# The order in which a mixture of experts works through sizes of 64, 96 and 128 slots

**Trace summary.** How to read it: one execution, slowest core, us unless ns; L and a number is a source line. 1 busy time by engine, 2 the same in 40 slices (tenths; PEclk the granted TensorE clock), 3 DMA queues, 4 the chain that set the end, 5 groups by cost and what they waited for, 6 DMA issues and landing times.

```text
span 1730.4 us, 44881 instructions
## 1 busy us (share of the span) xinstructions
PE 1646.3 (95%) x19428; PEld 1396.2 (81%) x19428; DVE 521.8 (30%) x1278; ACT 466.3 (27%) x930; POOL 194.5 (11%) x263
## 2 busy tenths in 40 slices
PE   7999999999999999999999899998989999898997
PEld 4899988798777678898979697896969789696754
DVE  7766785655357754100000000000000000000000
ACT  5245655533423432111111211121111111111111
POOL 0022000003331033101010000010010001001000
PEclk9999999999999999999999999999999999999999
DMA  5064233114437229899999999999999999999996
GB/s 231 19 217 120 81 124 104 43 62 134 138 114 278 83 96 398 316 380 389 407 399 402 407 407 392 408 404 395 406 406 397 396 404 399 391 400 409 389 360 262
DMA packets 99385, 500.42 MB, mean 289 GB/s; under 512 B 15198, under 2 KB 32694, under 8 KB 48496
## 3 DMA queue, kind: packets, MB, share of 16 engines
q1 hardware_dynamic: 84288, 458.39, 67.3%
q0 software_dynamic: 14768, 38.71, 8.1%
q10 hardware_dynamic: 144, 0.55, 0.1%
HBM read 485.61 MB, written 22.73 MB: 294 GB/s over the span
## 4 chain that ended last, share of the span: by engine, by line
PE 72%; DMA 19%; DVE 4%; SPq 2%; issue 1%; ACT 1%; POOL 0%; DVEq 0%; POOLq 0%; ACTq 0%
PE bank L1325 19%; DMA ring<-in_w_exp 16%; PE bank L1323 11%; PE bank L805 7%; PE bank L1320 6%; PE bank L705 5%; PE bank L860 5%; PE bank L732 3%; PE bank L1317 2%; SPq L625 2%; PE bank L1124 2%; PE bank L1379 1%; PE bank L873 1%; DMA slab<-in_w_tok 1%; PE bank L894 1%
## 5 line engine op out<-in xcount | busy, mean ns | idle before, releaser
L1323 PE MATMUL bank<-ring,slab 128*32 128x384 f32 x5760 | 639.0, 489 | 15.5 <-DMA ring<-in_w_exp 14.6
L1325 PE MATMUL bank<-ring,slab 128*32 128x128 f32 x5760 | 646.6, 274 | 0.6 <-issue 0.6
L1325 PEld LDWEIGHTS bank<-ring,slab 128*32 128x32 f32 x5760 | 624.8, 110 | 2.0 <-issue 1.3
L2599 DVE TENSOR_SCALAR slab<-bank 128x384 f32<-128x384 f32 (+2 forms) x64 | 33.0, 516 | 930.9 <-PE bank L1325 588.9
L1320 PE MATMUL bank<-ring,slab 128*64 128x256 f32 x2112 | 247.3, 387 | 33.0 <-DMA ring<-in_w_exp 32.2
L1323 PEld LDWEIGHTS bank<-ring,slab 128*32 128x32 f32 x5760 | 226.6, 109 | 25.8 <-DMA ring<-in_w_exp 17.2
L1320 PEld LDWEIGHTS bank<-ring,slab 128*64 128x64 f32 x2112 | 148.2, 139 | 121.5 <-DMA ring<-in_w_exp 44.2
L2752 POOL DMA_INDIRECT out_y<-slab,small x32 | 46.3, 1446 | 925.9 <-ACT slab L1845 587.2
L805 PE MATMUL bank<-ring_rounded 128*128 128x260 f32 x768 | 147.7, 291 | 0.0
L1825 ACT ACTIVATE slab<-bank 128x384 f32<-128x384 f32 (+2 forms) x64 | 29.3, 458 | 438.9 <-PE bank L1325 310.1
L805 PEld LDWEIGHTS bank<-ring_rounded 128*128 128x128 f32 x768 | 117.8, 188 | 14.0 <-issue 11.9
(11 more groups left out here) (545 smaller groups left out, 2134.3 us busy)
## 6 DMA issues: line engine op xcount, KB each, us to landing
ring<-in_w_exp SPq DMA_DIRECT2D x384, 1024.0 KB, 26.7
ring<-in_w_blk SPq DMA_DIRECT2D x40, 512.0 KB, 3.4
slab<-in_w_tok SPq DMA_DIRECT2D x4, 1304.0 KB
ring<-in_w SPq DMA_DIRECT2D x8, 512.0 KB, 3.5
ring<-in_w_out SPq DMA_DIRECT2D x2, 2048.0 KB, 15.4
xn<-in_xT SPq DMA_DIRECT2D x4, 520.0 KB, 5.0
ring<-in_k_cmp SPq DMA_DIRECT2D x32, 64.0 KB, 3.4
ring<-in_k_cmp POOLq DMA_DIRECT2D x32, 64.0 KB, 2.7
```

What stands on the lines that cost most here:

```text
L1323: mm(bank[32 * g:32 * g + 32, c, 0:384], rows(32 * g, 32), w[:, 0:384], start=first, stop=last)
L1325: r = mm(bank[96:128, c, P * g:P * (g + 1)], rows(32 * g, 32), w[:, 384:512], start=first and g == 0, stop=last and g == 2)
```

**Timings so far.**

- time, median of 3 runs: 1731.35 us (1731.32 to 1734.31)
- profiled execution: 1732.08 us, span 1730.4 us
- TensorE matmul busy: 1646.3 us (95%)
- VectorE, ScalarE, GpSimd busy: 30%, 27%, 11%
- DMA queue of the weights (q1): 458.39 MB of 500.42 MB, 67.3% of 16 engines' span
- expert weights: 384 transfers of 1024 KB, median 26.7 us from issue to landing
- chain that ended last: PE 72%, DMA 19% (16% expert weights into the ring)
- matmuls that turn the slot lists (L1299): 0.31 us for two on the chain, at 711 us
- TensorE waiting for expert weights from 700 us on: 32.2 us at 64 slots (33 times), 14.6 us at 96 slots (11 times)

**Computes.**

```python
gu = t_pad[tok] @ w_up[e] + b_up[e]          # 1024 -> 2048
a = jnp.minimum(gu[:, :D_FF], SWIGLU_LIMIT)
u = jnp.clip(gu[:, D_FF:], -SWIGLU_LIMIT, SWIGLU_LIMIT)
y = ((u + 1.0) * a * jax.nn.sigmoid(SWIGLU_ALPHA * a)) @ w_down[e] + b_down[e]
out = out.at[slot_tok].add(y * g[:, None])   # g: the row's gate for this expert
```

**Modification.** The constant `CAP` becomes another order of the same sizes: both orders have twenty places of 96 slots, eleven of 64 and one of 128. Before: 96, 96, nine times (96, 64, 96), 128, 64, 64. After: 96, 96, four times 64, 128, three times (64, 64, six times 96), 64. The loops of SyncE, ScalarE and VectorE are written out, and the matmuls that turn the slot lists go by runs of equal places: nine for tokens and nine for gates, where there were four and four.

```diff
-GROUP = (MID, FEW, MID)
-GROUPS = 9
-WIDE_AT = 2 + len(GROUP) * GROUPS
-CAP = (MID, MID) + GROUP * GROUPS + (P, FEW, FEW)
+CAP = (MID, MID) + 4 * (FEW,) + (P,) + 3 * (2 * (FEW,) + 6 * (MID,)) + (FEW,)
+RUNS = []
+for place in range(2, NE):
+    if CAP[place] == CAP[place - 1] and RUNS:
+        RUNS[-1] = (RUNS[-1][0], place + 1)
+    else:
+        RUNS.append((place, place + 1))
...
-            with sp.Fori(0, GROUPS) as t:
-                for i in range(3):
-                    expert(3 * t + (2 + i), 3 * t + (1 + i))
-            for n in range(WIDE_AT, NE):
+            for n in range(2, NE):
                 expert(n, n - 1)
...
-                    mm(bank[:, 0, to][:, WIDE_AT:WIDE_AT + 1], spread[P][x], e[:, WIDE_AT:WIDE_AT + 1], start=True, stop=True)
-                    mm(bank[0:MID, 0, to][:, 2:WIDE_AT], spread[MID][x], e[:, 2:WIDE_AT], start=True, stop=True)
-                    mm(bank[0:FEW, 0, to][:, 3:WIDE_AT:3], spread[FEW][x], e[:, 3:WIDE_AT:3], start=True, stop=True)
-                    mm(bank[0:FEW, 0, to][:, WIDE_AT + 1:NE], spread[FEW][x], e[:, WIDE_AT + 1:NE], start=True, stop=True)
+                    for a, b in RUNS:
+                        mm(bank[0:CAP[a], 0, to][:, a:b], spread[CAP[a]][x], e[:, a:b], start=True, stop=True)
...
-            with act.Fori(0, GROUPS - 1) as t:
-                for i in range(3):
-                    block_of(3 * t + (2 + i), i, GROUP[i], (GROUP + GROUP)[i + 1])
-            for n in range(WIDE_AT - 3, NE):
+            for n in range(2, NE):
                 block_of(n, role_of(n), CAP[n], CAP[n + 1] if n + 1 < NE else None)
...
-            with dve.Fori(0, GROUPS) as t:
-                for i in range(3):
-                    block_of(3 * t + (2 + i), i, GROUP[i], True)
-            for n in range(WIDE_AT, NE):
+            for n in range(2, NE):
                 block_of(n, role_of(n), CAP[n], n + 1 < NE)
```

**Forecast.** The prediction took weight transfers to bound the experts' stage. From 1731.3 us it subtracted 2 for the gap and 2 for the end and added 1 for small matmuls, giving 1728.3 us, range 1721 to 1733 us.

**After the run.** Change in run time: +0.28%.

| | before | after |
|---|---|---|
| time, median of 19 runs each | 1731.78 us (1729.01 to 1734.80) | 1735.48 us (1729.07 to 1747.12) |
| ratio of after to before | | 1.0028, 95% interval 1.0015 to 1.0040 |
| profiled execution | 1732.08 us, span 1730.4 us | 1733.57 us, span 1731.8 us |
| TensorE waiting for expert weights from 690 us on (64 slots + 96 slots) | 32.2 + 14.6 us, 44 times | 38.8 + 8.2 us, 59 times |

By the ratio the changed kernel is slower by about 0.28%, or 4.9 us (0.15 to 0.40%); the two medians differ by 3.7 us. The two profiled executions differ by only 1.5 us, so the whole of the difference can't be read from their spans; stages are compared instead.

A forecast was written before the change was run, and what follows sets the result against it.

The forecast's parts named there:

- The price of the ten more matmuls: Turning the slot lists: ten more small matmuls at 0.15 us each would add about 1 us.
- That the weight transfers set the pace: Experts' stage, from near 690 us: DMA engines full (share 1.02, 401 GB/s), TensorE busy 90.34 of 95 us.
- That the gap at the 128-slot expert would go: Third expert from the end: transfer gap (share 0.91) closes behind four small experts, gaining 1.5 or 2.7 us; 2 taken.
- That the uneven end would shrink: Last microseconds, share 0.07, about one engine of sixteen delivering: gain nothing or some 4 us; 2 taken.
- That the loops' branches are hidden: Loops of the experts' stage: their branches are hidden behind the queue, with no term in the sum.
- The way to a slower time that was named: Four small experts leave TensorE waiting, its clock falls, transfers stall behind the 128-slot expert: near 1737 us; slower, chance 0.16.

**Why the prediction was wrong.**

The prediction expected 1728.3 us, 3 us faster than before; the kernel became slower by 0.28%, or 4.9 us. Some 4 us of the difference are two gains that did not come, and 2 to 4 us a price that was put too low. The main cause is the set of small matmuls that turn the slot lists at about 710 us, ahead of the second expert's products: the new order has nine runs of places and so nine matmuls for each of the two lists instead of four, and their stationary size, the number of weight columns, alternates. In the trace of the changed kernel they and what follows up to the end of the second expert's up products take 31.27 us instead of 26.46 us. Put alone into the old kernel, with its old order and loops, such matmuls made it 0.32% slower (interval 0.16 to 0.49%), though a part of that goes with a lower mean clock of its executions, 0.9877 against 0.9905. With ten matmuls that cover the same places instead of eighteen, the changed kernel was 0.16% faster than the old one (0.01 to 0.31%).

- **The price of the ten more matmuls**, put at 0.15 us each and 1 us in all (ten times 0.15 would be 1.5), is the step that failed: the stretch grew by 4.81 us in that trace and by 3.34 us in a second trace of the same kernel. The row that it rested on showed 0.31 us for "x2", and that was taken for two matmuls; the table of the profile before says two as well. It is one: a float32 matmul stands in the trace as two records, as the timeline shows (the 128-slot piece is issued once for each list, and each time counted x2). So ten matmuls are 20 records, 433 against 453 in the stretch. What they cost at the full clock is read from the first list: nine alternating matmuls took 2.03 us, four took 0.82 us, so two lists are 2.4 us longer, 0.24 us for each matmul more. With the same nine issued by size, a list took 1.49 us.
- **What those matmuls did to the clock** was not in the sum, and is the other half of the 4.81 us. In the trace of the changed kernel the granted clock fell at about 710.3 us, amid the second list, to the lower of the two levels (0.50, 1.2 GHz) and was back at 720.5 us; the kernel before had 1.00 up to 714 us, 0.57 from 714 to 718 us, and 1.00 again behind that. So some 1.1 us were lost within the second list and 1.1 us in the products behind it, where the way from the first product to the end of the stretch took 739.25 - 714.70, or 24.55 us, against 23.41 us. In the second trace the clock fell 3.4 us into the small matmuls instead of 2.3 us, near their end, and the stretch grew less. The Trainium skill says, in TensorE: Matmul & The Clock Gate, section "What's actually happening", that the clock is throttled by default and that recent activity of TensorE releases it. This trace doesn't settle what counts as activity: the clock fell amid matmuls of one to six columns, while the profile counts TensorE as busy without a pause.
- **That the weight transfers set the pace** was right, and is why this delay counts: amid the experts the DMA share stayed at 1.01 to 1.02 in both kernels. Behind the small matmuls the ring is full of weights for the second expert, TensorE frees no piece, and the transfers nearly stand still: a share of 0.13 from 714 to 718 us, where it was 0.57. Against a full share 7.5 us of their time are lost in the stretch instead of 2.9 us.
- **That the gap at the 128-slot expert would go** was right (share 1.01 instead of 0.91 between 1660 and 1674 us), but the 2 us expected from it didn't come. Another gap opened at the end: between 22 and 10 us before the last wait for weights ended the share is 0.74 to 0.81 in the four traces of the new order, 1.01 to 1.02 in the four of the old one. The last expert still ends on late pieces at a share of 0.09, the work of one or two engines of sixteen. Whether the same engine had been busy all along, so that the old gap had cost nothing, or whether TensorE freed the room for the last pieces later, was not shown.
- **That the uneven end would shrink**, worth 2 us, missed too: the wait for weights on the last chain is 22.64 us, was 23.95 us. Of the order itself no gain is seen at all: with the loops written out alone the kernel's ratio is 0.9981, with the new order and ten slot matmuls on top 0.9984.
- **That the loops' branches are hidden** was at least not exact: written out alone they brought 0.19% (interval 0.05 to 0.34%), or 3.3 us. Where it comes from stays open; no run took it apart. This gain hides a part of what the slot matmuls cost: between the changed kernel (ratio 1.0028, or 1.0010 when it ran again) and the one with ten slot matmuls (0.9984) lie 0.26 to 0.44%, or 4.5 to 7.6 us, while their stretches differ by 3.2 to 4.6 us. The rest is within the noise of these ratios, and no row shows where it lies.
- **The way to a slower time that was named**, four small experts that let the clock fall before the 128-slot one, didn't happen: from 842.7 to 904.9 us the granted clock is 1.00, and that expert takes the same 44.0 us. That the time named for it, 1737 us, lies near the measured 1735.5 us is luck.

**What to carry to other kernels.**

When a change touches setup work of a few microseconds, look at what the bottleneck is doing right then: in a stage paced by transfers, small matmuls ahead of the products that free the buffers were not hidden. Find out how many records one instruction leaves in the trace before you price it from a row, and measure the stretch up to the next milestone, since a lower clock is part of the price. Filling one gap in the transfers gained nothing here, as another opened at the end: ask whether the last piece will land sooner.

**What the runs showed of the hardware.**

Changing the stationary size from matmul to matmul costs time: at a granted clock of 1.00, the same nine matmuls of a list (18 records of 32 rows and one to six columns) took 2.03 us when 64, 96 and 128 columns of weights alternated and 1.49 us when issued by size, 0.113 and 0.083 us a record. The Trainium skill says in TensorEngine Tiling (Array Packing), section "Key Properties", that changing the tiling mode drains TensorE; the two traces agree in so far as alternation costs 0.03 us a record, but no run shows that it is a drain. In the trace by size a record of 64 columns began 0.15 us after one of 96, where records of 96 follow each other at 0.085 us and those of 64 at 0.058 us.

A float32 matmul stands in these traces as two records: ten more matmuls were 20 more records.

The longest of these stretches also had the lowest clock, 0.84 against 0.94, though TensorE counts as busy in 30.22 of its 31.27 us. In that trace the clock fell 2.3 us into the small matmuls, with the profile showing TensorE busy in all of the 4 us before 710 us.
